# Reordering the backward stage of a hybrid attention and Fourier kernel: outputs ahead of the turn of x1

**Trace summary.** The page is one execution under the profiler, slowest core; times in us unless marked ns, Lnnn a source line. Parts: engine busy times, 40 slices in busy tenths (PEclk is TensorE's granted clock), DMA queues, the critical chain, the costliest instruction groups (busy, mean ns, idle before and its releaser), DMA issues.

```text
span 1248.0 us, 19669 instructions
## 1 busy us (share of the span) xinstructions
PE 1178.9 (94%) x7829; PEld 740.8 (59%) x7829; DVE 806.0 (65%) x1352; ACT 468.9 (38%) x862; POOL 186.9 (15%) x369
## 2 busy tenths in 40 slices
PE   4699999999989998999999999999999999999997
PEld 2455668878655554564575574574664764754753
DVE  4747584333645775578966766767666677667667
ACT  5554452333553444442442242232342332422432
POOL 2100000112142222211301110100101011011014
PEclk9789999999989998999999999999999999999999
DMA  9922111365133311302112112111112121121133
GB/s 313 315 88 68 34 48 64 122 226 162 46 130 119 119 68 51 102 18 68 34 35 68 35 38 65 68 35 35 68 35 68 35 68 34 35 68 34 35 152 152
DMA packets 75580, 104.77 MB, mean 84 GB/s; under 512 B 3447, under 2 KB 57948, under 8 KB 75484
## 3 DMA queue, kind: packets, MB, share of 16 engines
q1 hardware_dynamic: 75490, 103.53, 25.0%
HBM read 89.10 MB, written 14.42 MB: 83 GB/s over the span
## 4 chain that ended last, share of the span: by engine, by line
PE 55%; DVE 4%; issue 2%; POOL 1%; ACT 0%; POOLq 0%; DVEq 0%; ACTq 0%
PE bank L1553 55%; DVE region L2573 1%; DVE region L2660 1%; DVE small L797 1%; DVE stage L770 0%; PE bank L1632 0%; DVE region L754 0%; DVE wlo L754 0%; DVE region L2538 0%; POOL small L1139 0%; POOL small L970 0%; DVE region L2663 0%; ACT region L746 0%; POOL region L1080 0%; DVE consts L754 0%
## 5 line engine op out<-in xcount | busy, mean ns | idle before, releaser
L1553 PE MATMUL bank<-whi,region 128*128 128x512 f16 (+1 forms) x1872 | 491.1, 349 | 11.2 <-DVE region L2523 3.4
L1553 PE MATMUL bank<-wlo,region 128*128 128x512 f16 (+1 forms) x936 | 326.4, 349 | 0.0
L1553 PEld LDWEIGHTS bank<-whi,region 128*128 128x128 f16 x1872 | 185.1, 99 | 176.0 <-DVE region L2508 7.7
L1553 PE MATMUL bank<-region,whi 128*128 128x320 f16 (+2 forms) x1280 | 263.2, 300 | 2.4 <-ACT region L1483 2.4
L1553 PE MATMUL bank<-region 128*128 128x384 f16 (+11 forms) x1410 | 209.4, 323 | 6.1 <-DVE region L2225 2.9
L1553 PE MATMUL bank<-region,wlo 128*128 128x256 f16 (+2 forms) x640 | 192.1, 300 | 0.0
L1553 PEld LDWEIGHTS bank<-region 128*128 128x128 f16 (+5 forms) x1410 | 132.7, 133 | 73.6 <-issue 9.6
L1553 PEld LDWEIGHTS bank<-region,whi 128*128 128x128 f16 x1280 | 125.6, 99 | 53.0 <-issue 3.1
L1553 PEld LDWEIGHTS bank<-wlo,region 128*128 128x128 f16 x936 | 91.8, 98 | 78.1 <-issue 2.2
L2663 DVE SCALAR_TENSOR_TENSOR region<-bank,small,region 128x512 f32<-128x512 f32 x126 | 92.0, 745 | 27.4 <-PE bank L1553 27.1
L1498 ACT ACTIVATE region<-region,small 128x320 f16<-128x320 f32 (+1 forms) x112 | 59.5, 531 | 107.3 <-DVE region L2644 107.3
(11 more groups left out here) (203 smaller groups left out, 1248.6 us busy)
## 6 DMA issues: line engine op xcount, KB each, us to landing
stage<-in_w_fc SPq DMA_DIRECT2D x32, 1024.0 KB, 5.4
stage<-in_w_ada SPq DMA_DIRECT2D x16, 1024.0 KB, 5.3
x_with_position<-region SPq DMA_DIRECT2D x18, 512.0 KB, 3.3
region<-x_with_position SPq DMA_DIRECT2D x18, 512.0 KB, 4.1
region<-in_w_ada SPq DMA_DIRECT2D x8, 1024.0 KB, 11.3
stage<-in_w_in SPq DMA_DIRECT2D x8, 1024.0 KB, 5.6
out_dram<-region SPq DMA_DIRECT2D x9, 512.0 KB, 2.6
region<-in_x_sample SPq DMA_DIRECT2D x8, 512.0 KB, 9.5
```

Source lines behind the costliest of these rows:

```text
L1553: return nc.tensor.matmul(out, lhsT, rhs, start=start, stop=stop, skip_group_check=True)
```

**Old kernel.**

| | before |
|---|---|
| median of 3 runs | 1253.62 us (1252.47 to 1254.83) |
| profiled execution, its time | 1249.79 us |
| profiled execution, span | 1248.0 us |
| granted clock of the matrix engine, mean | 0.979 |
| TensorE busy | 1178.9 us (94%) |
| VectorE busy | 806.0 us (65%) |
| ScalarE busy | 468.9 us (38%) |
| GpSimd busy | 186.9 us (15%) |

**Reference program.**

```python
h = _rmsnorm(x, g_pre_mix) * (1 + sc_m) + sh_m
z = h @ w_in
q, k, v, g, lr_f, lr_b, u = jnp.split(z, SPLITS, axis=-1)
...
o_f, s_f = _gla_chunked(q, k, v, la_f, s0_fwd)
flip = lambda a: jnp.flip(a, axis=1)
o_b, s_b = _gla_chunked(flip(q), flip(k), flip(v), flip(la_b), s0_bwd)
o = _rmsnorm(o_f + flip(o_b), g_head).reshape(B, N, V_W) * jax.nn.silu(g)
y_fno = _fourier_mix(u)
y = jnp.concatenate([o, y_fno], axis=-1) @ w_out
x = x + gt_m * _rmsnorm(y, g_post_mix)
h = _rmsnorm(x, g_pre_mlp) * (1 + sc_f) + sh_f
f = jnp.square(jax.nn.relu(h @ w_fc1)) @ w_fc2
x = x + gt_f * _rmsnorm(f, g_post_mlp)
```

**Modification.** On the matrix engine, a step's outputs come before the turn of x1. A projection half computes its Fourier rows (k = 0 to 3) before it waits for the attention rows, and then the rest into the same bank. ScalarE squares the outputs before it makes the high part of the modulated x1; VectorE gates the outputs before it modulates. One chunk's squares move to the front of the stage, the high part of a later chunk from the end of step 7 into step 8 ahead of the projection's squares, two chunk maxima from the ends of steps 4 and 5 to steps 5 and 6 ahead of the gating, and one low part of a chunk from i = 3 to i = 2 in the stage before.

```diff
         if s >= W_LAG:
             flow.append(("w", s - W_LAG, 0))
+        flow.append(("o", s))
         if s >= X_LAG:
             flow.append(("x", s - X_LAG))
-        flow.append(("o", s))
         if s >= W_LAG:
             flow.append(("w", s - W_LAG, 1))
...
             scores(0)
+            chunk_square(2)
             act.wait_ge(s_sout, 16)
...
+                if s == NT - 1:
+                    chunk_high(act, ff_split)
                 if s >= W_LAG:
                     squares_w(s - W_LAG, 0)
...
-                if s >= X_LAG:
-                    high_2(s - X_LAG)
                 for hp in range(HK):
                     c = 4 * s + HK * hp
                     squares(B.take(act, ("o", s, hp))[:, 0:HK * DV], oss[:, c:c + HK], s_oss, DV)
+                if s >= X_LAG:
+                    high_2(s - X_LAG)
...
                 if s == 0:
-                    chunk_square(2)
                     chunk_square(3)
-                if s == 7:
-                    chunk_high(act, ff_split)
...
-            def three(out, ks, lhs, rhs):
+            def three(out, ks, lhs, rhs, first=True, last=True):
...
-                    ins = mm(out, x(k), y(k), n == 0, n == len(terms) - 1)
+                    ins = mm(out, x(k), y(k), first and n == 0, last and n == len(terms) - 1)
...
             def w_half(s, n):
 
                 j, key = b_order[s], ("wo", s, n)
+                if s == 0:
+                    if n == 0:
+                        B.wait_read(pe, ("Y1", 4))
+                    pe.wait_ge(s_wlo, len(zin) + 2 * n + 1)
+                bank = A.open(pe, key)
...
+                three(bank[:], range(0, 4), (lhs(0), lhs(1)), (rhs(0), rhs(1)), last=False)
                 if n == 0:
                     B.wait_read(pe, ("oT", s))
                 if s == 0:
-                    if n == 0:
-                        B.wait_read(pe, ("Y1", 4))
                     pe.wait_ge(s_wlo, len(zin) + 2 * n + 2)
...
-                three(bank[:], range(KT), (lhs(0), lhs(1)), (rhs(0), rhs(1))).then_inc(A.filled(key), 1)
+                three(bank[:], range(4, KT), (lhs(0), lhs(1)), (rhs(0), rhs(1)), first=False).then_inc(A.filled(key), 1)
...
-                if i == 3:
+                if i == 2:
                     chunk_low(dve, len(zin))
...
+                if s in (5, 6):
+                    chunk_max(dve, F + s - 5)
                 if s == 8:
                     chunk_low(dve, F)
+                gate_o(s)
                 if s >= X_LAG:
                     modulate_2(s - X_LAG)
-                gate_o(s)
                 for n in LATE.get(s, ()):
                     mod_cols(ada2[n])
-                if s in (4, 5):
-                    chunk_max(dve, F + s - 4)
```

More of the change, by code:

```diff
@@ L1892, in w_half @@
                 j, key = b_order[s], ("wo", s, n)
-                if n == 0:
-                    B.wait_read(pe, ("oT", s))
                 if s == 0:
@@ L1897, in w_half @@
                         B.wait_read(pe, ("Y1", 4))
-                    pe.wait_ge(s_wlo, len(zin) + 2 * n + 2)
+                    pe.wait_ge(s_wlo, len(zin) + 2 * n + 1)
                 bank = A.open(pe, key)
@@ L1906, in rhs @@
                     return lambda k: sets[k // 4][1][x][:, k % 4, :]
-                three(bank[:], range(KT), (lhs(0), lhs(1)), (rhs(0), rhs(1))).then_inc(A.filled(key), 1)
+                three(bank[:], range(0, 4), (lhs(0), lhs(1)), (rhs(0), rhs(1)), last=False)
+                if n == 0:
+                    B.wait_read(pe, ("oT", s))
+                if s == 0:
+                    pe.wait_ge(s_wlo, len(zin) + 2 * n + 2)
+                three(bank[:], range(4, KT), (lhs(0), lhs(1)), (rhs(0), rhs(1)), first=False).then_inc(A.filled(key), 1)
             def turn_x(s):
```

**After the run.** Faster: a run takes 1.4% less time than it did.

The changed kernel takes 1236.26 us (median of 4 runs, 1235.14 to 1236.99); the kernel before takes 1253.05 us (4 runs, 1252.45 to 1254.83). The ratio is 0.9863, with a 95% interval of 0.9846 to 0.9880: 16.8 us faster by the medians, 1.4% by the ratio, which is taken from the means. That lies outside the predicted range of 1245.5 to 1252.5. The profiled execution after took 1236.99 us, its span is 1235.2 us, 12.8 us under the span before. The profiled execution before, at 1249.79 us, was faster than every timed run of that kernel above; the other 4 us are taken up under "What stays open".

What follows compares the result with a forecast made beforehand. The matrix engine was taken to bound the stage, with only its waits to win. About 3 us net in step 8, nothing in earlier steps and 1 us for chunk steps gave 1249.6 us, range 1245.5 to 1252.5.

Steps and rivals of the forecast that it cites:

- 3 us in step 8: Last backward step: up to 6 us hidden, part given back in new waits, about 3 us net.
- nothing in the steps before it: Earlier backward steps: outputs hide the 0.9 us waits for x1, the bank wait grows by about as much; counted as nothing.
- 1 us for the chunk steps: Weight-chunk preparation steps: moved into idle time, worth 1 us.
- its first sentence: Whole stage: the matrix engine bounds it, busy in nearly every slice, and only its waits can be won.
- 2.9 us of half rate: Step 8, 24 products after the longest wait: 8.2 us against a usual 5.35; most of some 2.9 us comes back.
- the 3.30 us wait of step 8: Matrix engine waiting for the low attention rows: weight copy moved and Fourier half ahead should hide nearly all 3.30 us.
- a new wait of about 2 us for the scaled x1: Step 8, before the turn of x1: scaled x1 moves forward less than the matrix engine, costing about 2 us.
- up to 1 us at the turn of the attention rows: Step 8: squares now stand behind the weight copy, a new wait of up to 1 us.
- The way to the other side: Four steps: modulation delays each bank release 1 to 2 us, half rate returns, about 1257 us; slower 0.08.

**Why the prediction was right in direction and wrong in size.**

The prediction gave 1249.6 us, 3 to 4 us faster; measured were 1236.26 us, 16.8 us faster than 1253.05 us. The main cause of the outcome is that the four parts of the change are worth far more together than alone. The parts are two early chunk steps (a low part one iteration earlier, one chunk's squares at the front of the stage), the split of the projection half (Fourier rows ahead of its wait), the new order (outputs ahead of the turn of x1) and the later chunk steps (two maxima and a weight copy moved back). Alone, the two early chunk steps made the kernel 4.0 us faster and the split 0.9 us (within its uncertainty), while the new order made it 1.9 us and the later chunk steps 2.9 us slower: a sum of about zero, each known to within 1 to 2 us. In pairs, the early chunk steps with the split were worth 6.3 us and the order with the later chunk steps 7.3 us; all four are worth 16.8 us. A part alone moves a wait to the next place that another part empties, and a long wait is often paid for again by half rate behind it.

The prediction's sum was 3 us in step 8, nothing in the steps before it and 1 us for the chunk steps. By the two traces, 6.55 us are won up to the turn of step 1, 1.8 us from there to the turn of step 2, 0.5 us to the turn of step 7 and 3.7 us in step 8. Nor were only waits won, as its first sentence had it (its sum did hold up to 2.9 us of half rate): of the 12.7 us of the stage 6.4 us are idle time of the matrix engine, and 6.3 us are the same products done faster.

**The step that failed: 1 us for the chunk steps moved.** The prediction put them down as moved into idle time, 1 us in all, and looked for the gain in step 8. But before the change the two early ones held up the matrix engine. Alone the two early ones were worth 4.0 us, with the split 6.3 us. It is the largest piece, and it lies at the start of the stage. By the traces, the turn of step 1's attention rows comes 6.55 us earlier after the change; with the early chunk steps and the split alone it comes 6.57 us earlier. The chain there was this: VectorE made a 2.34 us low part of a weight chunk ahead of the copy for which the matrix engine waited 2.70 us (now 0.47), and ScalarE made the squares of two chunks, one of them now moved, ahead of the copies for which it waited 2.39 us (now 0.29). The low parts of the two chunks whose preparation goes on from those squares began at 360.10 us and begin at 355.68 us: 4.4 us, about the 2.3 us of the low part and the 2.1 us of the squares together. The list of waits before held both waits; the prediction read only those of the loop of steps.

**The split was judged only where its wait was longest.** The prediction counted its effect on the 3.30 us wait of step 8. In step 0 the split also lets the second projection half start when the low part of one chunk is done and not of both: at 358.09 us, when the pair runs from 355.68 to 360.30 us. With the early chunk steps but without the split, that half waited 3.65 us and took 8.17 us in place of 5.35 us, so that 1.5 us were left of the gain at the turn of step 1.

**Half rate was seen once and occurs in more places.** The prediction read 2.9 us of half rate behind the wait of step 8 and forecast that most of it would come back, which held: 24 products took 8.2 us before and 5.35 us after, and the clock granted between 486 and 498 us was 0.72 before and is 1.00 after (as it is from 470 to 486 us, where the same products now lie). It did not look for the other stretch, at 354 us, where the first products of step 0 ran at half rate (the half from 354.27 to 362.06 us, 7.8 us) and now run at full rate (349.17 to 354.51 us). One stretch is new: in step 7 a half took 7.0 us behind a wait of 1.72 us. In the projection halves alone, half rate cost 5.3 us before (2.4 and 2.9) and 1.7 us after. Two rows of the windows view before (window; its length; busy us and instructions of PE, PE's weight loads, DVE, ACT and POOL; granted clock; DMA share and GB/s):

```profile
345.00:360.00 15.00, 10.71 (x60) 6.08 (x59) 6.63 (x19) 8.46 (x14) 9.88 (x19) 0.77 0.14 47
...
486.00:498.00 12.00, 8.70 (x29) 3.53 (x30) 6.03 (x8) 5.66 (x9) 2.69 (x7) 0.72 0.11 44
```

The same windows after:

```profile
345.00:360.00 15.00, 12.20 (x89) 7.36 (x90) 9.41 (x16) 9.32 (x17) 8.23 (x16) 1.00 0.13 39
...
486.00:498.00 12.00, 10.78 (x61) 6.11 (x62) 7.36 (x16) 7.10 (x17) 1.69 (x5) 1.00 0.13 43
```

Products of 512 columns follow each other at 0.43 us at half rate (three from 461.73 to 463.01 us after the change) and at 0.22 us at full rate (24 in 5.35 us). The Trainium skill, in "TensorE: Matmul & The Clock Gate", Part 1, gives 1.2 and 2.4 GHz for the two states, with 426.7 and 215.7 ns between such products; this case's traces agree (0.43 and 0.22 us).

**Step 8 was right, in mechanism and size.** The weight copy no longer stood ahead of the attention rows, the Fourier rows ran ahead of the wait, and the 3.30 us wait was gone. Forecast were a new wait of about 2 us for the scaled x1, up to 1 us at the turn of the attention rows, and 3 us net. Measured: 1.63 us, 0.60 us, and 3.7 us net between the turns of steps 7 and 8 (20.2 us before, 16.5 us after).

**The steps between: nearly right.** The prediction counted nothing there, since outputs would hide the waits for x1 while VectorE would modulate directly ahead of the bank release. From step 2 to step 7 the traces show 0.5 us won; the waits for x1 are gone, and the bank waits grew from 3.4 to 4.3 us. But 1.8 us were also won between the turns of steps 1 and 2, where a 1.62 us wait for the gated outputs is gone, and the new order alone shows the same 1.8 us. That wait was not in the prediction.

**The way to the other side was a real mechanism, but not of the whole change.** The prediction named bank releases 1 to 2 us later and half rate behind them. With the order alone just that happened: bank waits of 2.25 and 2.34 us, and the kernel was 1.9 us slower. With the later chunk steps moved as well, these waits were 0.94 and 0.98 us. From the turn of step 2 to that of step 7, where of the later steps only the maxima are in play, the order alone lost 3.8 us and the two together won 2.0 us. So the maxima, which the prediction lumped into its 1 us, are what makes the order pay there.

**What stays open.** The stage accounts for 12.7 us by the two traces, and the medians differ by 16.8 us. The other 4 us have no shown cause. That the traced execution of the kernel before was a quick one is likely: it took 1249.79 us, below each of its 40 timed runs, and in six of the seven changed kernels the medians show 1.0 to 4.1 us more gain than the traces do. Part of it can lie in step 0: of three other traces that leave step 0 as it was, one reaches its end like the trace of before and two 1.4 and 1.7 us later. Part can lie behind the stage, where all kernels are the same: that stretch took 695.4 us in the traces before and after, and 696.2 to 698.0 us in the six others. Single parts were not taken out of the whole, so which of the four could be left out at the least loss is not known.

**What to carry to other kernels.**

List all waits of the busiest engine from the first instruction that the change touches, also those ahead of the loop, and ask of each what its releaser's engine did just before: a 2 us preparation step there passes through every later link, as here 2.3 and 2.1 us did. Judge the parts of a reordering together: here four parts that were worth -4.0, -0.9, +1.9 and +2.9 us alone made -16.8 us, since each moved a wait into a place that another one clears. When some rows of an operand are late, start the product on the rows that are there, and look for every place where the same wait stands, not only the longest.

**What the runs showed of the hardware that was not expected.**

Between 1.7 and 2.4 us the length of a wait did not tell whether half rate followed. Waits of the matrix engine of 3.30, 3.65 and 4.28 us were followed by half rate (24 products in 8.2 and 8.17 us, a turn in 1.97 us), one of 1.40 us was not. In between it went either way at the same place: after 2.39 us in step 0 of the kernel before the products came at half rate, and in an execution of a kernel with an unchanged step 0 at full rate; after 1.72 us in step 7 of the changed kernel they came at 0.43 us, and after 1.79 us there, with only the order and the later chunk steps changed, at full rate. So the same instructions took up to some 2 us more or less in these traces. The Trainium skill, in "TensorE: Matmul & The Clock Gate", Part 1, says that at the start of a kernel the number of products at the low rate varies from run to run; the traces show the like in the middle of one (7.04 us and 5.35 us for the same unchanged second half of step 0, whose wait was 3.65 us and 0.53 us).
